# Seven products for eight: a 2x2 block identity in the projection of the last attention block

### Which function is being tuned?

```python
proj = h @ w_in                      # (256 x 1024) @ (1024 x 10240)
qkv = proj[..., :9216].reshape(B, S, 3, 3, 16, 64)
gate = proj[..., 9216:]
q = apply_partial_rotary(rms_norm(qkv[:, :, 0], q_g), cos, sin)
k = apply_partial_rotary(rms_norm(qkv[:, :, 1], k_g), cos, sin)
v = qkv[:, :, 2]
# three dilated causal windows per head, their outputs combined by a softmax
# over the windows' log-sum-exps, then o * silu(gate) @ w_out, added to x
```

### What does the change do?

Of the ten units of a round, eight are now taken as two sets of four (in the first round one set of four, so seven sets in all). A set is the product of the 2x2 blocks of tokens and input channels (128 tokens by 512 channels each) with 2x2 blocks of weights (512 channels by 512 columns each). It is computed with seven block products in place of eight, by sums of the token blocks, made once, and of the weight blocks, made for each set by VectorE. A unit of the stream is now 512 channels by 512 columns, and a matmul of the projection moves 512 columns. The other twelve units are computed plainly in the wide form. Three of the seven results of a set are added by VectorE to rows that ScalarE had taken from PSUM. VectorE divides the results of attention one step later than before. The gate's silu is applied to the rows in SBUF and not while they leave PSUM. The ring of this block has six slots, and the seventh holds sums.

```diff
-DSW_HALVES = [[(DSW_ORDER[i // T], i % T) for i in range(*at)] for at in
-              ((0, 3), (3, 6), (6, 9), (9, 12), (12, 14), (14, 16), (16, 18), (18, 20))]
+DSW_STEPS = [[(0, 0), (0, 1), (0, 2)], [(0, 3), (0, 4), (0, 5)], [(0, 6), (1, 0), (1, 1)],
+             [(1, 2), (1, 3), (1, 4)], [(1, 5), (1, 6)], [("wide", 0, 0), ("wide", 0, 1)],
+             [("wide", 1, 0)], [("wide", 1, 1)]]
+SUMMED = ("act", "dve", "act", "act", "dve", "dve", "act")
...
+            def summed_product(key, i):
...
+                left = {0: lambda k: hT[:, k, 0:P], 1: lambda k: hT[:, KH + k, 0:P], 6: lambda k: hT[:, KH + k, P:S]}
+                side = {2: 1, 3: 0, 4: 2, 5: 3}
+                right = {0: s11, 1: s21, 4: units[1][0], 5: s22, 6: s21}
+                for k in range(KH):
...
+                    m = pe.matmul(ps[:, b, :], lhs, rhs, start=k == 0 and i in (0, 1, 3),
+                                  stop=k == KH - 1, skip_group_check=i not in (0, 1, 3))
...
+            def token_sums():
+                a11, a12, a21, a22 = (hT[:, KH * k:KH * (k + 1), t * P:(t + 1) * P] for t in range(T) for k in range(2))
+                tt(S_OF[0], a21, a22, ALU.add)
+                tt(S_OF[1], S_OF[0], a11, ALU.subtract)
+                tt(S_OF[2], a11, a21, ALU.subtract)
+                tt(S_OF[3], a12, S_OF[1], ALU.subtract)
...
+            def first_sum(key, before):
...
+                for i in range(2):
+                    tt(D_T1[i], unit_half(units[1][0], i), unit_half(units[0][0], i), ALU.subtract)
+            def next_sums(key):
...
+                for i in range(2):
+                    tt(D_T2[i], unit_half(s22, i), D_T1[i], ALU.subtract, c=sums if i else step)
+                for i in range(2):
+                    tt(unit_half(s12, i), unit_half(s22, i), unit_half(s12, i), ALU.subtract, c=sums if i else step)
+            def last_sum(key):
...
+                for i in range(2):
+                    tt(unit_half(s, i), unit_half(s, i), D_T2[i], ALU.subtract, c=sums if i else step)
+            def summed_in(qd, g, i):
...
+                a = (RA, RB)[qd % 2][:, t, b * WC:(b + 1) * WC]
+                tt(a, ps[:, at, :], a, ALU.add, c=took)
...
-                def quad_norm(qd, n):
-                    if n == NORM_STEP - 2:
-                        squares(qd, 0)
-                    if n == NORM_STEP:
-                        squares(qd, 1)
-                    if n == NORM_STEP + 1:
-                        scaled(qd, 0)
-                    if n == NORM_STEP + 2:
-                        scaled(qd, 1)
+                def items(qd, n):
+                    first, second = ("dsw", qd, 0), ("dsw", qd, 1)
+                    if n == 0:
+                        summed_in(qd, 0, 1)
+                        last_sum(first)
+                    if n == 1:
+                        summed_in(qd, 0, 4)
+                        first_sum(second, first)
+                        summed_in(qd, 0, 5)
+                    if n == 2:
+                        next_sums(second)
+                        summed_in(qd, 1, 1)
+                    if n == 3:
+                        last_sum(second)
+                        squares(qd, 0)
+                        summed_in(qd, 1, 4)
+                    if n == 4:
+                        summed_in(qd, 1, 5)
+                        squares(qd, 1)
+                    if n in (5, 6):
+                        scaled(qd, n - 5)
+                    if n == TURN_STEP and qd < QUADS - 1:
+                        first_sum(("dsw", qd + 1, 0), second)
+                        next_sums(("dsw", qd + 1, 0))
```

More of the change, by code:

```diff
@@ L25 @@
 RING_MIX = 7
+RING_DSW = 6
+WC = 2 * UC
+KH = KC // 2
 D_FF = 2816
@@ L56 @@
 FOX_ORDER = (0, 1, 3, 2)
-DSW_ORDER = (0, 1, 2, 3, 4, 5, 9, 6, 7, 8)
 FOX_HALVES = [[(j, t)] for j in FOX_ORDER for t in range(T)]
-DSW_HALVES = [[(DSW_ORDER[i // T], i % T) for i in range(*at)] for at in
-              ((0, 3), (3, 6), (6, 9), (9, 12), (12, 14), (14, 16), (16, 18), (18, 20))]
+DSW_STEPS = [[(0, 0), (0, 1), (0, 2)], [(0, 3), (0, 4), (0, 5)], [(0, 6), (1, 0), (1, 1)],
+             [(1, 2), (1, 3), (1, 4)], [(1, 5), (1, 6)], [("wide", 0, 0), ("wide", 0, 1)],
+             [("wide", 1, 0)], [("wide", 1, 1)]]
+DSW_BLOCKS = ((0, 1), (3, 2))
+DSW_WIDE = 4
+SUMMED = ("act", "dve", "act", "act", "dve", "dve", "act")
+UNIT_ENDS = (2, 4, 5, 6)
+SILU_STEP = 2
 NORM_STEP = 4
@@ L63, with summed_units, dsw_units @@
 TURN_STEP = 7
+def summed_units(ha, hb):
+    return [(0, ha), (0, hb), (1, hb), (1, ha)]
+def dsw_units(q):
+    first = summed_units(*DSW_BLOCKS[0]) if q else [(kh, b) for b in DSW_BLOCKS[0] for kh in range(2)]
+    return first + summed_units(*DSW_BLOCKS[1]) + [(kh, DSW_WIDE) for kh in range(2)]
 def heads_at(qd):
@@ L118, in stream_plan @@
     after = [("fox", 0, 4 * q + j) for q in range(QUADS) for j in FOX_ORDER] + [("foxo", 0, j) for j in range(4)]
-    after += [("dsw", 0, 10 * q + j) for q in range(QUADS) for j in DSW_ORDER] + [("dswo", 0, j) for j in range(4)]
+    after += [("dsw", 0, 10 * q + j) for q in range(QUADS) for j in range(10)] + [("dswo", 0, j) for j in range(4)]
     return before, experts, after
@@ L130, in ring_plan @@
         in_ffn = name[:2] in ("w1", "w2", "w3") or (name == "part" and (l == 1 or j >= 20))
-        n = RING if in_ffn else RING_MIX
+        n = RING if in_ffn else RING_DSW if name[:3] == "dsw" else RING_MIX
         if out and n != kind:
-            order, at = sorted(range(RING_MIX), key=lambda s: last[s][0]), 0
+            order, at = sorted(range(min(n, RING_MIX)), key=lambda s: last[s][0]), 0
             if n == RING:
@@ L143, in ring_plan @@
         at += 1
-    return out
+    return out, last[RING_DSW][2]
 class Count:
@@ L176, in two_blocks @@
     n_before, n_experts, n_after = (len(u) for u in stream_plan())
-    plan = ring_plan()
+    plan, spare_free = ring_plan()
     names = stream_plan()[0]
@@ L210, in two_blocks @@
         causalT = sb("causalT", P, P)
-        dist = sb("dist", P, S)
-        lev = sb("lev", P, len(LEVELS), P)
+        early = sb("early", P, len(LEVELS) * P + S)
+        lev = early[:, 0:len(LEVELS) * P].rearrange("p (n s) -> p n s", n=len(LEVELS))
+        dist = early[:, len(LEVELS) * P:]
         lev_near = lev[:, 0:2, :].rearrange("p a b -> p (a b)")[:, 0:192].rearrange("p (n s) -> p n s", n=6)
@@ L295, in two_blocks @@
         out_written = sem("out_written")
+        sums_made = sem("sums_made")
+        gate_made = sem("gate_made")
         ticket = {}
@@ L348, in two_blocks, with by_k, unit_k, unit_half @@
         OG = YT[:, :, :, :].rearrange("p b h s -> p (b h s)")[:, 0:T * D].rearrange("p (t d) -> p t d", t=T)
+        S_TOP = part_sum[:, :].rearrange("p (i k s) -> p i k s", i=2, k=KH)
+        S_LOW = YT[:, 2, :, :].rearrange("p h s -> p (h s)").rearrange("p (i k s) -> p i k s", i=2, k=KH)
+        S_OF = [S_TOP[:, 0], S_TOP[:, 1], S_LOW[:, 0], S_LOW[:, 1]]
+        def by_k(a):
+            return a.rearrange("p (k c) -> p k c", c=WC)
+        D_T1 = [by_k(ring[:, RING_DSW, i * 2 * WC:(i + 1) * 2 * WC]) for i in range(2)]
+        D_T2 = [by_k(gates_row[:, 1, :]), by_k(early[:, 0:2 * WC])]
+        def unit_k(s, k):
+            return ring[:, s, k % KH * WC:(k % KH + 1) * WC]
+        def unit_half(s, i):
+            return by_k(ring[:, s, i * 2 * WC:(i + 1) * 2 * WC])
         gate_h = RA[:, 0, 0:1024].rearrange("p (n c) -> p n c", n=2)
@@ L505, in unit_full, with finish @@
                 taken_by(who, banks, key)
-            def finish(m, who, banks, key, parts=1):
+            def finish(m, who, banks, key, parts=1, later=False):
                 c, sem_ = (for_dve, burst_for_dve) if who == "dve" else (for_act, burst_for_act)
@@ L512, in finish @@
                 full[key] = (banks[0], sem_, c.n)
-                taken_by(who, banks, key, parts)
+                if not later:
+                    taken_by(who, banks, key, parts)
             def transposes(who, key, ins, width=P, parts=1):
@@ L1022, in experts @@
                     state["unit"] = u0 + NE * EXPERT_UNITS
-            def attention(groups, tag, name, halves, qk, val, turn, then=None):
+            sums = Count(sums_made)
+            def summed_product(key, i):
+                if i == 0:
+                    u = state["unit"]
+                    state["unit"] += 4
+                    ticket["units", key] = [plan[u + j] for j in range(4)]
+                units = ticket["units", key]
+                s11, _, s22, s21 = (u[0] for u in units)
+                b = next_bank("U")
+                if i in (0, 1):
+                    s, fill, _ = units[0 if i == 0 else 3]
+                    pe.wait_ge(landed[s], 16 * fill)
+                if i in (2, 4, 6):
+                    pe.wait_ge(*sums.more())
+                left = {0: lambda k: hT[:, k, 0:P], 1: lambda k: hT[:, KH + k, 0:P], 6: lambda k: hT[:, KH + k, P:S]}
+                side = {2: 1, 3: 0, 4: 2, 5: 3}
```

(230 more changed lines are left out.)

1 line of the change is left out of this document (removed).

### What did one profiled run look like?

The page is one execution under the profiler, slowest core; times in us unless marked ns, Lnnn a source line. Parts: engine busy times, 40 slices in busy tenths (PEclk is TensorE's granted clock), DMA queues, the critical chain, the costliest instruction groups (busy, mean ns, idle before and its releaser), DMA issues.

```text
span 2331.6 us, 49885 instructions
## 1 busy us (share of the span) xinstructions
PE 2269.8 (97%) x22220; PEld 1801.6 (77%) x22220; DVE 881.6 (38%) x1903; ACT 463.2 (20%) x853; POOL 27.2 (1%) x66
## 2 busy tenths in 40 slices
PE   8999999999999999989999999999999999999998
PEld 6888767777688877677777777877778868888884
DVE  3675642665434562322022021121123442343443
ACT  2333312000125332110000000000003341232232
POOL 2000000000000000000000000000000000000000
PEclk9999999999999999999999999999999999999999
DMA  9553255777433324549999999999963324333320
GB/s 390 200 199 128 105 220 191 278 293 276 170 140 131 133 103 145 217 180 401 402 401 401 395 402 401 403 405 404 408 254 127 109 91 156 118 124 127 109 73 19
DMA packets 75532, 538.06 MB, mean 231 GB/s; under 512 B 8552, under 2 KB 8560, under 8 KB 11440
## 3 DMA queue, kind: packets, MB, share of 16 engines
q1 hardware_dynamic: 72864, 526.14, 58.1%
q0 software_dynamic: 1360, 4.85, 0.6%
q10 hardware_dynamic: 1088, 3.81, 0.4%
HBM read 529.90 MB, written 4.85 MB: 229 GB/s over the span
## 4 chain that ended last, share of the span: by engine, by line
PE 93%; DVE 3%; ACT 2%; issue 1%; DMA 0%; DVEq 0%; ACTq 0%; SPq 0%
PE ps L901 20%; PE ps L476 17%; PE ps L432 15%; PE ps L443 11%; PE ps L925 7%; PE ps L933 4%; PE ps L744 4%; PE ps L855 3%; PE ps L519 2%; PE ps L769 2%; PE ps L1084 2%; PE ps L1038 1%; PE ps L1054 1%; ACT ring L1419 1%; DVE ring L1796 1%
## 5 line engine op out<-in xcount | busy, mean ns | idle before, releaser
L901 PEld LDWEIGHTS ps<-hT,ring 128*64 128x64 f32 x11264 | 474.8, 138 | 45.9 <-issue 41.3
L901 PE MATMUL ps<-hT,ring 128*64 128x96 f32 x11264 | 485.7, 247 | 6.9 <-DVEq L2480 4.4
L476 PE MATMUL ps<-ring,hT 128*128 128x256 f32 x1792 | 401.0, 380 | 2.7 <-DVE hT L1796 2.1
L476 PEld LDWEIGHTS ps<-ring,hT 128*128 128x128 f32 x1792 | 335.5, 190 | 52.3 <-issue 5.0
L432 PE MATMUL ps<-ring,hT 128*128 128x256 f32 x1664 | 366.0, 380 | 0.0
L432 PEld LDWEIGHTS ps<-ring,hT 128*128 128x128 f32 x1664 | 314.1, 190 | 44.6 <-issue 2.5
L1419 ACT ACTIVATE RA<-ps 128x192 f32<-128x192 f32 (+2 forms) x159 | 69.9, 440 | 1120.7 <-PE ps L901 586.8
L1796 DVE TENSOR_TENSOR RA<-ps,RA 128x192 f32<-128x192 f32 (+1 forms) x99 | 39.1, 395 | 635.8 <-PE ps L901 552.4
L443 PE MATMUL ps<-hT,ring 128*128 128x256 f32 (+1 forms) x1280 | 269.0, 370 | 0.1
L443 PEld LDWEIGHTS ps<-hT,ring 128*128 128x128 f32 x1280 | 232.0, 190 | 33.1 <-issue 3.1
L925 PE MATMUL ps<-ring,RA 128*64 128x512 f32 x704 | 168.0, 594 | 0.2 <-issue 0.2
(11 more groups left out here) (301 smaller groups left out, 1719.1 us busy)
## 6 DMA issues: line engine op xcount, KB each, us to landing
ring<-stream SPq DMA_DIRECT2D x497, 1024.0 KB, 8.9
slots_scratch<-YT ACTq DMA_DIRECT2D x7, 384.0 KB, 8.1
x_rows<-x SPq DMA_DIRECT2D x2, 512.0 KB, 13.5
gates_row<-bgate SPq DMA_DIRECT2D x1, 1024.0 KB, 19.0
QT<-bgate SPq DMA_DIRECT2D x1, 1024.0 KB, 21.0
rows_scratch<-RB ACTq DMA_DIRECT2D x2, 512.0 KB, 4.5
out<-x_rows SPq DMA_DIRECT2D x2, 512.0 KB, 2.7
rowt<-rows SPq DMA_DIRECT2D x1, 460.0 KB, 16.0
```

Source lines behind the costliest of these rows:

```text
L476: m = pe.matmul(ps[:, b, t * UC:(t + 1) * UC], hT[:, k, t * P:(t + 1) * P], ring[:, s, k * UC:(k + 1) * UC], start=k == 0, stop=k == KC - 1)
L901: m = pe.matmul(ps[64 * j:64 * (j + 1), b, c * CAP:(c + 1) * CAP], ring[:, s, k * UC + c * P + 64 * j:k * UC + c * P + 64 * (j + 1)], hT[: ...
```

### What were the times without the change?

| | |
|---|---|
| median of three runs | 2339.29 us (2334.09 to 2339.95) |
| span of the profiled execution | 2331.6 us |
| TensorE matmuls busy | 2269.8 us, 97% |
| VectorE busy | 881.6 us, 38% |
| ScalarE busy | 463.2 us, 20% |
| round from 2052 to 2138 us: TensorE, VectorE, ScalarE busy | 84.92, 36.12, 26.89 us |
| granted TensorE clock in that round | 1.00 |

### What happened to the run time?

The edit hardly moved the run time (-0.35%).

| | before | after |
|---|---|---|
| median | 2339.32 us (2333.91 to 2340.88, 8 runs) | 2330.21 us (2323.61 to 2333.41, 8 runs) |
| ratio after / before, 95% interval | | 0.9965 (0.9952 to 0.9977) |
| span of the profiled execution | 2331.6 us | 2331.7 us |
| last block: its first projection matmul to the end of the span | 1928.49 to 2331.6: 403.1 us | 1936.92 to 2331.7: 394.8 us |
| idle time of TensorE in the last block (sum over its timeline) | 10.0 us | 22.3 us |

What follows compares the result with a forecast made beforehand. The prediction took TensorE to bound the last block: 24 us saved in matmuls, less 9 us of waits and 1 us at the opening, net 14 us, giving 2325 us, range 2315 to 2337.

Steps and rivals of the forecast that it cites:

- The saving in matmuls: Last block: 584 matmul instructions of 512 columns replace 1280 of 256, so TensorE loses 21 to 30 us, likeliest 24.
- VectorE has room for the sums: Last block's rounds: two sets add about 24 us to some 36 us of VectorE work in an 86 us round; it fits.
- strongest way to a slower kernel: VectorE's queue: sums and PSUM additions delay scores or product banks, 5 us in seven sets, 35 us, 2360 us; slower given 0.08.
- The wait ahead of the transposes in step 7: TensorE arrives 3.5 us earlier, VectorE's scaling chain keeps its length: about 3 us waiting in three rounds, 9 us given back.
- The opening: Start of the last block, where row scaling again follows the last product: may cost 1 us more.

### Why was the prediction right in sign and range, and where a term was off?

The time forecast was 2325 us with a range of 2315 to 2337 us; it came to 2330.21 us. Its terms are taken one by one. Two sizes in the sum were too favourable (the wait, and a loss of clock set at nothing) and two too cautious (the saving and the opening), so the errors offset each other in part.

**The saving in matmuls: right.** 24 us (21 to 30) were forecast from replacing 1280 instructions of 256 columns by 584 of 512. Summed over the timelines, from the start of each group of projection matmuls to the next start without idle time, the projection took 278.5 us before and 255.6 us after. In the latter, 2.9 us are lost to half clock, in the three halves of units behind the waits (4.42, 4.38 and 4.35 us against 3.43); at full clock it is 252.7 us, so the identity and the wide form saved 25.7 us (by the unrounded sums, 278.46 - 252.74). The forecast read 213 ns for an instruction of 256 columns off a row that gives 218 (10.46 us by 48), and its 427 ns for 512 columns, the lower bound, stands in no row of before; its sum took 218, and the 434 ns measured lie inside its 427 to 442.

**VectorE has room for the sums: right.** In the round from 2099.4 to 2188.2 us VectorE was busy for 59.87 us of 88.8, 24 us more than the 36.12 us before, as forecast. The sums took 1225 ns for 1024 elements. The Trainium skill, page "VectorE: DVE Perf Modes", section "The TRN2 errata", gives (N + 151) / 0.96 ns for a float32 addition of two tensors, an estimate of 1224 ns here; the trace agrees. With most of the weight sums left out in three rounds the kernel took 2331.89 us, no less than with them: the forecast's strongest way to a slower kernel, sums that hold up scores and banks, did not occur.

**The wait ahead of the transposes in step 7: the right place, but the term was too small.** In the last of a round's attention steps TensorE transposes the next round's queries and keys, for which VectorE's row scaling in steps 5 and 6 (the rows are normalized and rotated) must be done. The forecast had TensorE come 3.5 us earlier while VectorE's chain keeps its length, 3 us of waiting in three rounds, 9 us. The wait was 4.1 us a round, 12.4 us in all. TensorE came 3.7 us earlier: from VectorE's start on the score of step 5 to the end of TensorE's step 6 it was 17.6 us before (2065.36 to 2082.91) and 13.9 us after (2069.09 to 2082.96). VectorE's chain did not keep its length: from the same start to the end of the scaling it took 16.8 us before (to 2082.17) and 17.3 us after (to 2086.43), because with results taken one step later two divisions lie in it and not one. And the slack was smaller than the forecast's rows suggest. Between the end of the scaling and the transposes (2082.17 to 2083.04) there seemed to be 0.9 us. But the transposes also need a PSUM bank that VectorE empties with the division of an attention result behind the scaling, and that division ended at 2082.89 before, with TensorE's step 6: no slack. After, it ended at 2086.94, 4.0 us behind TensorE, and the transposes started at 2087.09. What the division's place in the queue costs by itself was not tried; 0.5 us lie between its end and that of the scaling.

**The clock behind the wait: a term that the forecast lacked.** After 4.1 us idle, TensorE's granted clock was 0.52 for 4.9 us. The transposes and the plainly computed half of a unit behind the wait took 7.17 us; with the wait filled by idle matmuls, at a clock of 1.00, they took 5.30 us. So 1.8 to 1.9 us a round, 5.5 us in three, were lost there.

**The opening: 1 us forecast as lost, and not lost.** The wait for the scaling there was 0.62 us after and 0.92 us before; with the two waits behind it TensorE's idle time was 2.6 us in both. The opening was even 0.9 us quicker after, as 16 of its transposes ran at a granted clock of 1.00 in that execution (2.70 us) and at 0.55 in the one before (3.62 us). Traces of later variants with the same code at the opening show either (1.00 with the rotation left out, 0.54 with the filled waits), so this is no gain of the change.

Sum by the rows: 25.7 - 12.4 - 5.5 = 7.8 us, and the last block was 8.3 us shorter, 0.9 of it by the clock at the opening. The forecast said 24 - 9 - 1 = 14 us.

The main cause of the outcome: the change saves 26 us of matmuls, and the three waits for the row scaling with the half clock behind them take 18 us of it back. With the rotation left out of the scaling in three rounds, which makes VectorE's chain 4.7 us shorter, the waits fell from 4.1 to 0.3 us and the kernel from 2330.21 to 2312.26 us; the kernel before, with the rotation left out in the same way, stayed at its time (ratio 0.9993, 0.9983 to 1.0003). With nothing left out and only the last plain half of each round moved ahead of the transposes, the kernel took 2316.68 us. That the part of the program ahead of the last block is as fast as before is not settled to better than a few us: in the traces the block began between 1928.5 and 1938.7 us, with the lower granted clock ahead of it where it began later (17.1 us of clock missing for 1936.9 us, 10.2 us for 1928.5 us).

### What carries over to other kernels?

When work is taken from the bounding engine, find the point where that engine next needs another one's result, and ask how much later that result was ready than needed before: here the slack was zero, as VectorE's last result came at 2082.89 us and TensorE asked for it at 2082.91, so the half of a unit (3.5 us of matmuls) taken from ahead of that point became a wait at once. Take the work away behind such a point, or move what is left ahead of it, as the half moved here, which alone made the block 14.8 us shorter. If results are taken later, their PSUM banks come free later too, behind whatever the queue does in between: here 0.5 us behind the scaling that the same transposes waited for.

### What did the runs show of the hardware?

After the change three float32 transposes ended a step, TensorE stood idle for 4.1 us, and the granted clock was 0.75 in the mean of the idle stretch and 0.52 in the 4.9 us of work that followed, in each of three rounds (0.74 and 0.52, 0.73 and 0.53 in the others); in the 6.5 us behind that it was 1.00. The two levels are 2.4 and 1.2 GHz. The Trainium skill, page "TensorE: Matmul & The Clock Gate", section "Part 1: The HAM clock gate", says that the clock is halved after the engine has been idle and comes back once it has worked; the trace agrees. What I had not expected is its weight: each wait of 4.1 us cost nearly half as much again, 1.8 to 1.9 us. Matmuls of no use that filled the wait kept the clock at 1.00 and brought that back.

A pass of 16 float32 transposes at the block's opening, behind waits of 0.9 to 1.2 us, took 3.62 us before (granted clock 0.55 in the 3.7 us around it), 2.70 us after (1.00) and 3.71 us with the waits of the rounds filled (0.54). What decides in which executions the clock falls there was not tried.
